# Paired weight transfers, chunk-wise delta-rule products, decays formed between tokens, last block by halves, embedding scaled at the gates

**Profile.** The page is one execution under the profiler, slowest core; times in us unless marked ns, Lnnn a source line. Parts: engine busy times, 40 slices in busy tenths (PEclk is TensorE's granted clock), DMA queues, the critical chain, the costliest instruction groups (busy, mean ns, idle before and its releaser), DMA issues.

```text
span 3023.8 us, 42408 instructions
## 1 busy us (share of the span) xinstructions
PE 2973.5 (98%) x14487; PEld 2455.1 (81%) x14487; DVE 2015.8 (67%) x2667; ACT 1410.5 (47%) x1797; POOL 314.3 (10%) x275
## 2 busy tenths in 40 slices
PE   8999999999999999999999999999999999999997
PEld 7888777788888888886878888888888888888886
DVE  6765877656677776667577667776655666666665
ACT  6444446544444444445555543333545444444443
POOL 0003860000000000000000154333000000000000
PEclk9999999999999999999999999999999999999999
DMA  6554443466555555553565433332765565555554
GB/s 221 178 186 159 140 147 132 156 196 210 182 189 178 194 188 194 187 188 125 188 214 187 166 119 112 112 118 96 240 219 195 186 192 189 186 191 188 188 182 135
DMA packets 145653, 525.71 MB, mean 174 GB/s; under 512 B 16416, under 2 KB 17184, under 8 KB 144800
## 3 DMA queue, kind: packets, MB, share of 16 engines
q1 hardware_dynamic: 140416, 504.25, 51.0%
q0 software_dynamic: 1536, 11.78, 1.1%
q10 hardware_dynamic: 3616, 8.52, 0.9%
HBM read 516.09 MB, written 8.39 MB: 173 GB/s over the span
## 4 chain that ended last, share of the span: by engine, by line
PE 65%; issue 25%; DVE 4%; POOL 3%; ACT 1%; DMA 1%; DVEq 0%; ACTq 0%; POOLq 0%; SPq 0%
PE bank L2053 19%; PE bank L2055 19%; PE bank L2054 19%; DVE w_lo L1283 1%; PE bank L2146 1%; PE bank L2477 1%; PE bank L2469 1%; PE bank L2078 1%; ACT w_hi L727 1%; POOL qk_rs L563 1%; DMA w_raw<-weights 0%; PE bank L2284 0%; PE bank L2487 0%; POOL delta L694 0%; POOL delta L686 0%
## 5 line engine op out<-in xcount | busy, mean ns | idle before, releaser
L1283 DVE TENSOR_TENSOR w_lo<-w_raw,w_hi 128x1024 fp32r<-128x1024 f32 x952 | 1193.9, 1264 | 789.6 <-ACT w_hi L727 788.7
L727 ACT CAST w_hi<-w_raw 128x1024 fp32r<-128x1024 f32 x952 | 1000.0, 1052 | 1410.7 <-PE bank L2055 1386.7
L2053 PE MATMUL bank<-w_hi,a_hi 128*128 128x512 f32 x2816 | 1118.9, 397 | 2.1 <-DVE w_lo L1283 1.7
L2055 PE MATMUL bank<-w_hi,a_lo 128*128 128x512 f32 x2816 | 1098.6, 390 | 0.0
L2054 PE MATMUL bank<-w_lo,a_hi 128*128 128x512 f32 x2816 | 1097.6, 390 | 0.0
L2053 PEld LDWEIGHTS bank<-w_hi,a_hi 128*128 128x128 f32 x2816 | 529.8, 188 | 115.9 <-issue 9.5
L2055 PEld LDWEIGHTS bank<-w_hi,a_lo 128*128 128x128 f32 x2816 | 529.2, 188 | 112.2
L2054 PEld LDWEIGHTS bank<-w_lo,a_hi 128*128 128x128 f32 x2816 | 530.0, 188 | 106.3 <-issue 1.9
L539 POOL TENSOR_TENSOR rstd<-rstd,neg_half 128x2 f32<-128x2 f32 x7 | 5.5, 787 | 1927.1 <-DVE rstd L1312 1927.1
L2053 PE MATMUL bank<-w_hi,m_hi 128*128 128x512 f32 x512 | 200.1, 391 | 5.1 <-DVE m_lo L1999 5.1
L2055 PE MATMUL bank<-w_hi,m_lo 128*128 128x512 f32 x512 | 200.0, 391 | 0.0
(11 more groups left out here) (383 smaller groups left out, 2488.9 us busy)
## 6 DMA issues: line engine op xcount, KB each, us to landing
w_raw<-weights SPq DMA_DIRECT2D x952, 512.0 KB, 4.2
gate<-gate_st ACTq DMA_DIRECT2D x8, 512.0 KB, 3.3
h<-gate ACTq DMA_DIRECT2D x8, 512.0 KB, 5.2
gain<-gains POOLq DMA_DIRECT2D x3, 1024.0 KB, 7.2
h<-x_tok SPq DMA_DIRECT2D x4, 512.0 KB, 9.9
w_proj_sb<-w_proj POOLq DMA_DIRECT2D x1, 2048.0 KB, 10.0
h_rest<-h POOLq DMA_DIRECT2D x1, 2048.0 KB, 13.3
h<-h_rest POOLq DMA_DIRECT2D x1, 2048.0 KB, 10.1
```

What stands on the lines that cost most here:

```text
L727: nc.scalar.copy(w_hi[:, s, :], w_raw[:, s, :]).then_inc(hi_ready, 1)
L1283: V.tensor_tensor(w_lo[:, s, :], w_raw[:, s, :], w_hi[:, s, :].bitcast(F32), ALU.subtract).then_inc(lo_ready, 1)
L2053: T.matmul(psum[t][:], left_hi[:, ts], wh, start=first, stop=False)
L2055: last = T.matmul(psum[t][:], left_lo[:, ts], wh, start=False, stop=final)
```

**Timings so far.**

| | before |
|---|---|
| median of 3 | 3024.98 us |
| the profiled execution | 3025.64 us, span 3023.8 us |
| TensorE busy | 2973.5 us (98%), 14487 matmuls |
| VectorE busy | 2015.8 us (67%) |
| ScalarE busy | 1410.5 us (47%) |
| GpSimd busy | 314.3 us (10%) |
| memory read | 516.09 MB, 173 GB/s over the span |
| first weight matmul starts | 14.87 us |
| last weight matmul starts | 3011.28 us |

**Task.**

```
# block 1: h = x; parallel state-space mixer and windowed attention, gated FFN, gated embedding
proj = rmsnorm(h) @ w_in                      # z, xbc, dt, q, k, v
y_ssm = ssd(xs, dt, a, B, C)                  # exp(differences of cumulated decays) * (C B^T), per head
h = h + concat(norm(y_ssm * silu(z)), attention(q, k, v)) @ w_out
h = h + (silu(g) * u) @ w_down                # g, u = conv(rmsnorm(h) @ w_up)
h = h + sigmoid(rmsnorm(h) @ w_ple_gate) * rmsnorm(p @ w_ple_proj)      # the embedding
# block 2: gated delta rule (chunks of 64 tokens, two directions) and a Fourier branch
m = where(strict, (k*beta) @ k.T * decay, 0)  # 64 x 64 in each chunk
sol = triangular_solve(m + eye, [v*beta, k*beta*exp(gc)])
x = x + (gate_a * y_a + gate_f * y_f) @ w_o
x = x + square(relu(rmsnorm(x) @ w_mlp_up)) @ w_mlp_down
out = rmsnorm(x)
```

**Modification.** The weight stream after its first four slabs comes in transfers of two slabs. TensorE does a slab's eight matmuls with `w_hi` first and its four with `w_lo` after, with a wait before each part. The first transfers are ordered anew and the first chunk needs two operand pieces in place of four. In the state-space part VectorE forms a masked operand (`ssm_later`) from which TensorE's product gives the differences of the decays, and ScalarE takes the exponential straight from PSUM; GpSimd does the rotation of queries and keys after both tokens' decay products. The embedding's normalization moves from one piece ahead of the gates into the loop over the gates. In the delta rule each product inside a chunk is written as two of 64 x 64 outputs in place of one of 128 x 128, and updates and slab splits are ordered anew. The last MLP block prepares its operand by halves; its last two column chunks, and the norm and store of the output, go by halves of the tokens.

```diff
             def load(u, q):
-                for s in range(QUAD):
-                    sp_.wait_ge(lo_ready, QUAD * (u - 1) + s + 1)
-                    sp_.dma_start(w_raw[:, s, :], wstream[q, s]).then_inc(raw_loaded[s], 16)
+
+                for s in range(0, QUAD, 2):
+                    sp_.wait_ge(lo_ready, QUAD * (u - 1) + s + 2)
+                    sp_.dma_start(w_raw[:, s:s + 2, :], wstream[q, s:s + 2].rearrange("s p n -> p s n")).then_inc(raw_loaded[s], 16)
             with sp_.Fori(1, Q_MIX) as q:
...
                     if t == 0:
                         qk_root(g)
-                    qk_norm(g, t)
+                        qk_scaled(g, 0)
+                qk_rotated(g, 0)
+                qk_scaled(g, 1)
+                qk_rotated(g, 1)
...
                 def decays(t):
-                    act.wait_ge(seg_ready, TT * g + t + 1)
-                    nc.scalar.activation(ssm_w, ssm_w, ACT.Exp).then_inc(seg_exp, 1)
+
+                    n = TT * g + t
+                    act.wait_ge(row_mm, n + 1)
+                    if n:
+                        act.wait_ge(ydiag_mm, n)
+                    for b in range(2):
+                        last = nc.scalar.activation(ssm_w[:, 4 * b:4 * b + 4].rearrange("p a s -> p (a s)"), bank[4 + b][:], ACT.Exp)
+                    last.then_inc(seg_exp, 1)
...
+            gained(TR_ATTN, C_ATTN, 0)
             for s in range(QUAD):
-                gained(TR_ATTN, C_ATTN, s)
+                gained(TR_ATTN, C_ATTN, s + 1)
...
+            act.wait_ge(ff_t, N_FF + N_FF2)
+            j = N_FF2 - 1
+            for b in range(2):
+                half = slice(2 * b, 2 * b + 2)
+                nc.scalar.activation(m_relu[:, half].rearrange("p k s -> p (k s)"), bank[6 + b][:], ACT.Relu).then_inc(ff_silu, 1)
+                act.wait_ge(ff_silu, N_FF + 2 * j + b + 1)
+                nc.scalar.activation(m_hi[:, half], m_relu[:, half], ACT.Square).then_inc(ff_hi, 1)
+
+            def end_squares(t, n):
+
+                act.wait_ge(pair_free[n % 2], 2 * (U_MLP + 2 * j + 2 - n % 2) + 2 * (n // 2) + t + 1)
+                cols = slice(n * NC, (n + 1) * NC)
+                nc.scalar.activation(xn_m[:, t, cols], h[:, t, cols], ACT.Square, accum_out=stat[:, t, n:n + 1]).then_inc(stat_ready, 1)
+
...
+            def later_tokens(n):
+
+                g, t = divmod(n, TT)
+                shape = [P, HPG, P]
+                if n:
+                    dve.wait_ge(row_mm, n)
+                V.scalar_tensor_tensor(ssm_later, before[:].unsqueeze(1).to_broadcast(shape), 0.0,
+                                       adt[:, t, g * HPG:(g + 1) * HPG].unsqueeze(2).to_broadcast(shape), ALU.is_equal, ALU.mult).then_inc(seg_ready, 1)
...
-            normalize(pe_tok, pe_tok, N_POST, G_POST)
+            mean_square(N_POST)
...
             late_operand(Q_GATE, TR_PLE, C_PLE, N_PLE)
+            root_of(N_POST)
+            dve.wait_ge(gain_loaded, 16 * (G_POST + 1))
             for n in range(D // NC):
...
                 cols = slice(n * NC, (n + 1) * NC)
+                normalized_piece(pe_tok, n, N_POST)
                 for t in range(TT):
                     dve.wait_ge(sig_ready, TT * n + t + 1)
+                    dve.wait_ge(normed, NORMED[G_POST - 1] + TT * n + t + 1)
                     last = V.tensor_tensor(sig[:, t], sig[:, t], pe_tok[:, t, cols], ALU.mult)
                 step(last)
...
                 for hd in heads:
                     differences(hd, hd.eT, ALU.min)
-                split(q + 1, 1, 4)
+                split(q + 1, 1, 2)
                 updates(1)
-                split(q + 2, 0, 1)
+                split(q + 1, 2, 4)
                 updates(2)
                 masked_scores()
+                split(q + 2, 0, 1)
+                updates(3)
                 split(q + 2, 1, 2)
-                updates(3)
+                updates(4)
                 split(q + 2, 2, 3)
-                updates(4)
+                updates(5)
                 split(q + 2, 3, 4)
-                updates(5)
...
+            mlp_down(N_QUADS - 4, range(D // NC - 1))
+
+            j = N_FF2 - 1
+            for b in range(2):
+                half = slice(2 * b, 2 * b + 2)
+                dve.wait_ge(ff_silu, N_FF + 2 * j + b + 1)
+                V.tensor_tensor(m_act[:, half].rearrange("p k s -> p (k s)"), m_relu[:, half].rearrange("p k s -> p (k s)"),
+                                bank[6 + b][:], ALU.mult).then_inc(ff_mul, 1)
+                dve.wait_ge(ff_mul, N_FF + 2 * j + b + 1)
+                dve.wait_ge(ff_hi, N_FF + 2 * j + b + 1)
+                V.tensor_tensor(m_lo[:, half], m_act[:, half], m_hi[:, half].bitcast(F32), ALU.subtract).then_inc(ff_lo, 1)
+            mlp_down(N_QUADS - 4, range(D // NC - 1, D // NC))
+
...
             def slab(q, s, products, psum, start, stop, part=range(SLAB_KT)):
+                pe.wait_ge(hi_ready, QUAD * q + s + 1)
+                for j in part:
+                    wh = w_hi[:, s, j * NC:(j + 1) * NC]
+                    for t in range(TT):
+                        for n, left in enumerate(products[j]):
+                            T.matmul(psum[t][:], left[:, t * P:(t + 1) * P], wh, start=start and j == 0 and n == 0, stop=False)
                 pe.wait_ge(lo_ready, QUAD * q + s + 1)
                 for j in part:
-                    left_hi, left_lo = products[j]
-                    wh = w_hi[:, s, j * NC:(j + 1) * NC]
                     wl = w_lo[:, s, j * NC:(j + 1) * NC]
                     for t in range(TT):
-                        ts = slice(t * P, (t + 1) * P)
-                        first = start and j == 0
-                        final = stop and j == SLAB_KT - 1
-                        T.matmul(psum[t][:], left_hi[:, ts], wh, start=first, stop=False)
-                        T.matmul(psum[t][:], left_hi[:, ts], wl, start=False, stop=False)
-                        last = T.matmul(psum[t][:], left_lo[:, ts], wh, start=False, stop=final)
+                        last = T.matmul(psum[t][:], products[j][0][:, t * P:(t + 1) * P], wl, start=False, stop=stop and j == SLAB_KT - 1)
                 if SLAB_KT - 1 in part:
                     last.then_inc(slab_done, 1)
...
                     n = TT * g + t
+                    pe.wait_ge(seg_ready, n + 1)
                     if n:
-                        pe.wait_ge(seg_ready, n)
+                        pe.wait_ge(seg_exp, n)
                     for a in range(HPG):
-                        last = T.matmul(bank[4 + a // 4][:, (a % 4) * P:(a % 4 + 1) * P],
-                                        adt[:, t, g * HPG + a:g * HPG + a + 1].to_broadcast([P, P]), before[:], start=True, stop=True)
+                        last = T.matmul(bank[4 + a // 4][:, (a % 4) * P:(a % 4 + 1) * P], ssm_later[:, a], before[:], start=True, stop=True)
...
+                chunks = [slice(c * CHUNK, (c + 1) * CHUNK) for c in range(P // CHUNK)]
+
+                def by_chunk(out, left, right):
+
+                    for r in chunks:
+                        last = T.matmul(out[r, r], left[:, r], right[:, r], start=True, stop=True)
+                    return last
+
...
-                            last = T.matmul(hd.at(2, n), hd.mk[:, t, d], hd.r[:, t, d], start=True, stop=True)
+                            last = by_chunk(hd.at(2, n), hd.mk[:, t, d], hd.r[:, t, d])
...
-                            last = T.matmul(hd.at(2, n), hd.t[:, t, d], hd.zz[:, t, d], start=True, stop=True)
+                            last = by_chunk(hd.at(2, n), hd.t[:, t, d], hd.zz[:, t, d])
...
-                            ts = slice(t * P, (t + 1) * P)
-                            last = T.matmul(hd.at(1, TT * (1 - a) + t), hd.qk[:, 1, ts], hd.qk[:, a, ts], start=True, stop=True)
+                            for r in chunks:
+                                ts = slice(t * P + r.start, t * P + r.stop)
...
                 level_z(LEVELS - 1)
                 level_rz(LEVELS - 1)
+                gate_slab(8, [0])
...
-                for n in range(8, 11):
+                gate_slab(8, [1])
+                for n in range(9, 11):
                     gate_slab(n)
...
-            pe.wait_ge(ff_lo, N_FF + 2 * N_FF2)
-            mlp_down(N_QUADS - 2, U_MLP + 2 * (N_FF2 - 1))
+
+            use = U_MLP + 2 * (N_FF2 - 1)
+            for n in range(2):
+                pe.wait_ge(pair_free[n], 2 * (use + 2 - n))
+                for s in range(2):
+                    pe.wait_ge(ff_lo, N_FF + 2 * (N_FF2 - 1) + s + 1)
+                    slab(N_QUADS - 2, 2 * n + s, [(m_hi[:, 2 * s + k], m_lo[:, 2 * s + k]) for k in range(SLAB_KT)],
+                         pair[n], s == 0, s == 1)
+            for t in range(TT):
+                ts = slice(t * P, (t + 1) * P)
+                for n in range(2, DC):
+                    pe.wait_ge(pair_free[n % 2], 2 * (use + 3 - n % 2))
+                    for i in range(2 * n - QUAD, 2 * n - QUAD + 2):
```

(152 more changed lines are left out.)

26 lines of the change are left out of this document (17 added, 9 removed).

**Outcome.** New time over old: 0.9964, so close to no change.

| | before | after |
|---|---|---|
| median | 3025.06 us (3024.2 to 3029.71, 7 runs) | 3015.76 us (3013.17 to 3017.01, 7 runs) |
| ratio | | 0.9964, 95% interval 0.9953 to 0.9975 |
| profiled execution, span | 3025.64 us, 3023.8 us | 3016.17 us, 3014.1 us |
| TensorE | 2973.5 us, 14487 matmuls | 2957.7 us, 15191 matmuls |
| VectorE, ScalarE | 2015.8, 1410.5 us | 2011.3, 1409.8 us |

A forecast was written before the change was run, and what follows sets the result against it. The prediction took TensorE to bound the kernel nearly everywhere, so that time could come only from fewer TensorE microseconds or its few holes. Its terms, 19 + 5 + 5 + 7 + 3 = 39 us, gave 2986 us, range 2962 to 3006 us.

The forecast's parts named there:

- The start: Before the first weight matmul, which came at 14.87 us: the change gives about 3 us.
- Paired transfers: Plain stretches: transfer size does not move the end; contrary case, some 25 us of stalls, about 3040 us; slower: chance 0.04.
- A second wait per slab: Plain stretches: the wait at a slab's start leaves no visible gap, so none is expected from a second one.
- The delta rule: About 350 products as two of 64 columns, about 0.04 us a record: 0.214 to 0.16 us a product, about 19 us less.
- Decays between tokens: Stretch from 300 us and its neighbour: decays no longer wait for GpSimd's rotation, filling idle TensorE time, 5 us.
- The embedding at the gates: Stretch from 1350 us: normalization off the way to the gates recovers most of 4.65 us idle and lowered clock, 5 us.
- The last block and the output by halves: Last block, which waits 5.11 us and starts at half speed: 4 us by halves; output by halves some 3 us more.

**Why the forecast of 2986 us was wrong.**

The change made the kernel 9 us faster (3015.8 us), where 39 us and a range of 2962 to 3006 us were forecast. **The main cause of the gap is the first chunk's new order, which costs 25 us between the first and the eighth slab, 21.5 us net of the earlier start**: with that order alone put back the changed kernel took 22.6 us for this part, as before, and 2998.1 us in all, 17.6 us less (its first matmul comes 6 us later); with that order alone added the kernel before went from 3028.9 to 3056.1 us.

- *The start, forecast to give 3 us: this is the step that failed.* It looked at when the first weight matmul begins (14.87 us before) and put what follows at nothing. The first matmul did come 3.5 us earlier, and the eighth slab 21.5 us later. But ScalarE was told to scale operand piece s + 1 before it rounds slab s, and that piece is transposed by TensorE only after slab s - 1. So a slab, a transposition, a scaling and a rounding follow each other with no overlap, for six slabs: 6.97 us a slab (the first 8.1 us) where it had been 2.7 to 3.2 us (the first 5.0 us). With only the order of scaling and rounding turned round, on ScalarE and VectorE, the slabs came 3.2 us apart and the kernel took 2996.5 us. Even so the start gave nothing: thirteen slabs in, that kernel was 0.4 us behind the kernel before, as TensorE waits 2.5 us behind the eighth slab. The diff showed this; the rows of before could not, since it had four pieces in hand.
- *The clock made it worse.* In that loop TensorE waited 1.95 us in each turn and part of its matmuls went from 0.23 us to 0.43 us apart, from the level of 2.4 GHz to that of 1.2 GHz; the granted clock over the first 75 us was 0.86 in place of 1.00. A slab took 4.57 us instead of 2.72 us. With single transfers one such turn ran at full clock and took 5.39 us, so the lower clock adds 1.6 us to a turn. There were five such turns, and the slab behind them was 1.6 us longer too (4.42 us, and 2.85 us at full clock with the rounding first). So an estimate of the clock's part is 9 to 10 of the 25 us; the waits make most of the rest. The Trainium skill, "TensorE: Matmul & The Clock Gate", section "HAM oscillation — how this bites in real kernels", describes a kernel in which TensorE works in bursts and its clock falls in every turn. The trace agrees in the swings (0.75 over a turn); there the waits are for transfers and longer, here they were 1.95 us and for ScalarE.
- *Paired transfers, for which the sum had no term: wrong in one place.* The plain stretches, of which the prediction said it, did not change their pace (341 matmuls in 75 us in both). But the first projection of block 2, where other large transfers run beside the weights, went from 152.7 to 159.3 us, and to 153.4 us with single transfers. The whole kernel gained 6.8 us by single transfers, of which the trace has 2.5 us in the first slabs, where a turn ran at full clock; once the first chunk was mended it gained 4.2 us. With pairs TensorE waits 2.6 us of the projection for `w_hi`, with single transfers in the changed kernel not at all, and the granted clock there is 0.97 with pairs, 0.99 with single transfers and was 1.00 before. The argument took one row of undisturbed transfers for all.
- *A second wait per slab costs nothing: right* in those same stretches.
- *The delta rule, forecast 19 us: measured 18.9 us, but made up otherwise.* Eight products went from 1.71 to 1.08 us, 0.034 us a record where 0.04 us was assumed. Over the stretch that is 27.0 us, yet putting whole products back cost only 14.5 us in it. With halves TensorE's waits grow by 6.2 us, mostly for the updates and copies between the products, whose work stays the same (the prediction said that some might be given back so), and 6.3 us more lie in longer distances between the other matmuls, most of them right beside the small products; why is open. The other 4.3 us of the stretch, which the sum did not have, are there with whole products too, with the new order of updates and slabs. The Trainium skill, "TensorEngine Tiling (Array Packing)", section "Overview", gives up to twice the speed where one dimension is at most 64; the 1.71 to 1.08 us, 1.6 times the speed, stay below that.
- *Decays between tokens, forecast 5 us: 5.3 us.* TensorE's waits for GpSimd's decay products there went from 3.7 to 1.0 us and the granted clock from 0.99 to 1.00. In three kernels that differ from the changed one only in the first chunk and, one of them, in the transfers, the clock fell once in this stretch, and it gave 3.7 to 3.8 us.
- *The embedding at the gates, forecast 5 us: 6.5 us.* The wait for VectorE went from 4.65 to 1.14 us and the granted clock from 0.95 to 1.00.
- *The last block and the output by halves, forecast 4 and 3 us: 6.0 us together.* The wait ahead of the last product went from 5.11 to 2.26 us. These three steps were right in mechanism and near in size, by the differences of the two traces; no run undid them one by one.

The stretches that did not grow sum to -40 us. The kernel with the rounding first and single transfers took 2992.3 us, 32.8 us less than the kernel before (31.3 us in the trace). Most of the difference is the start: by the ninth slab that kernel is 1.7 us behind the kernel before, and not 3.5 us ahead. The first projection still takes 1.5 us more than before, and the state-space stretch and the last MLP block's give 1.6 us less each than in the changed kernel, as the clock fell once in each.

**What to carry to other kernels.**

When a prologue is cut shorter, follow one full turn of the loop that it leaves behind: list for each engine what stands ahead of the item that the next one waits for. Work for turn s + 1 that is placed ahead of work for turn s on any in-order engine joins two engines into a ring, and the ring's length, not the busiest engine, is then the pace. The order to write is: first what the next consumer wants now, then what it wants later. And a starting time is no gain by itself; compare the time at which the steady pace is reached.

**What the runs showed of the hardware.**

- Turns of 6.97 us with a wait of 1.95 us in each had a granted clock of 0.75, and one such turn, 5.39 us long, had 1.00. With the same first-chunk order in the kernel before, and waits of 3.21 us, three turns of 6.6 us in a row had their matmuls at full clock (0.97 over the three), while other turns of that loop were at half clock and 9.3 us long. So the idle time of a turn alone does not tell what the clock will do. Why the turns differ was not tried.
- Eight products of 128x128 float32 outputs, of which only the two diagonal 64x64 blocks are wanted, take 1.71 us whole and 1.08 us as 64x64 products: 0.034 us a record, where 0.04 us had been the estimate.
- Transfers of 1 MB landed in 4.8 us by the median and those of 512 KB in 4.2 us, yet the larger ones cost time in one stretch: a pair is issued only when both buffers are free, and where other transfers ran the longest wait for a pair was 13.9 to 14.7 us and for a single one 12.4 to 13.4 us.
